# Reordering the conditioning panels, one low-part split and the squares of a chunk in the first stage of a decoder layer

**Profiler page.** How to read it: one execution, slowest core, us unless ns; L and a number is a source line. 1 busy time by engine, 2 the same in 40 slices (tenths; PEclk the granted TensorE clock), 3 DMA queues, 4 the chain that set the end, 5 groups by cost and what they waited for, 6 DMA issues and landing times.

```text
span 483.6 us, 8066 instructions; the slowest of 8 cores (472.9 to 483.6 us)
## 1 busy us (share of the span) xinstructions
PE 438.7 (91%) x3455; PEld 386.6 (80%) x3455; DVE 163.8 (34%) x322; ACT 157.9 (33%) x308; POOL 97.2 (20%) x85
## 2 busy tenths in 40 slices
PE   0547989999999999999998998999999999999995
PEld 0225858987888888888787686977999999999995
DVE  1321374601002365474654353339343111000004
ACT  2321574403203663336465252566223011000002
POOL 3240624304600330215256033000020000000000
PEclk9958899999999999999999897999999999999999
DMA  7999942799865000610053334073999999993001
GB/s 188 331 333 311 312 115 83 224 301 319 293 175 175 0 1 8 190 64 1 14 162 88 113 109 127 1 195 114 303 335 338 329 334 340 344 325 121 1 1 46
DMA packets 16229, 86.64 MB, mean 179 GB/s; under 512 B 2217, under 2 KB 6714, under 8 KB 8002
## 3 DMA queue, kind: packets, MB, share of 16 engines
q1 hardware_dynamic: 14032, 81.73, 52.7%
q0 software_dynamic: 1280, 4.20, 3.3%
q10 hardware_dynamic: 882, 0.21, 0.2%
HBM read 84.75 MB, written 1.38 MB: 178 GB/s over the span
## 4 chain that ended last, share of the span: by engine, by line
PE 76%; ACT 7%; DVE 6%; DMA 5%; issue 2%; POOL 1%; SPq 1%; another core or an unknown queue 1%; DVEq 0%; ACTq 0%
PE psum L850 12%; PE psum L1047 12%; PE psum L696 9%; PE psum L698 8%; PE psum L697 8%; DMA w_whole<-ada 5%; PE psum L901 4%; PE psum L865 3%; PE psum L702 3%; PE psum L872 2%; PE psum L779 2%; PE psum L803 2%; DVE pa_sums L1278 1%; PE psum L753 1%; ACT w_hi L1123 1%
## 5 line engine op out<-in xcount | busy, mean ns | idle before, releaser
L696 PE MATMUL psum<-w_hi,hT 128*128 128x256 f32 (+1 forms) x320 | 95.4, 298 | 2.0 <-POOL w_lo L479 1.2
L698 PE MATMUL psum<-w_hi,hT 128*128 128x256 f32 (+1 forms) x320 | 91.4, 285 | 0.2 <-issue 0.2
L697 PE MATMUL psum<-w_lo,hT 128*128 128x256 f32 (+1 forms) x320 | 91.4, 286 | 0.0
L479 POOL TENSOR_TENSOR w_lo<-w_raw,w_hi 128x1024 fp32r<-128x1024 f32 (+1 forms) x24 | 60.4, 2536 | 126.4 <-ACT w_hi L1123 126.4
L696 PEld LDWEIGHTS psum<-w_hi,hT 128*128 128x128 f32 x320 | 61.5, 192 | 12.8 <-issue 11.8
L697 PEld LDWEIGHTS psum<-w_lo,hT 128*128 128x128 f32 x320 | 61.8, 193 | 0.1
L698 PEld LDWEIGHTS psum<-w_hi,hT 128*128 128x128 f32 x320 | 61.4, 192 | 0.0
L1047 PE MATMUL psum<-hidden,w_late 128*128 128x136 f32 x512 | 59.5, 279 | 0.0
L1047 PEld LDWEIGHTS psum<-hidden,w_late 128*128 128x128 f32 x512 | 59.4, 190 | 0.0
L850 PE MATMUL psum<-h2T,w_late 128*128 128x136 f32 x448 | 52.1, 279 | 0.0
L850 PEld LDWEIGHTS psum<-h2T,w_late 128*128 128x128 f32 x448 | 52.0, 190 | 0.0
(11 more groups left out here) (264 smaller groups left out, 661.0 us busy)
## 6 DMA issues: line engine op xcount, KB each, us to landing
w_late<-wup SPq DMA_DIRECT2D x16, 1024.0 KB, 22.2
w_late<-wdown SPq DMA_DIRECT2D x16, 1024.0 KB, 17.2
w_raw<-win SPq DMA_DIRECT2D x11, 1024.0 KB, 6.5
ada_whole_g<-ada SPq DMA_DIRECT2D x5, 2048.0 KB, 11.8
ada_whole_v<-ada SPq DMA_DIRECT2D x3, 2048.0 KB, 11.5
xT_raw<-xT SPq DMA_DIRECT2D x3, 1376.0 KB, 26.0
w_whole<-ada SPq DMA_DIRECT2D x4, 1024.0 KB, 19.4
w_late<-wout SPq DMA_DIRECT2D x4, 1024.0 KB, 8.3
```

The costliest lines, as they stand in the source:

```text
L479: eng.tensor_tensor(lo[s][:, c], raw[s][:, c], hi[s][:, c], ALU.subtract).then_inc(s_lo, 1)
L696: pe.matmul(out, w_hi, x_hi, start=(k == 0), stop=False)
L697: pe.matmul(out, w_hi, x_lo, start=False, stop=False)
L698: return pe.matmul(out, w_lo, x_hi, start=False, stop=last)
```

**Old kernel.**

| what | value |
|---|---|
| time, median of 3 runs | 502.85 us (494.48 to 512.82) |
| profiled execution, its own time | 485.3 us |
| its span, slowest core (core 2) | 483.6 us |
| spans of the 8 cores | 472.9 to 483.6 us |
| TensorE busy | 438.7 us (91%) |
| VectorE, ScalarE, GpSimd busy | 163.8, 157.9, 97.2 us |
| TensorE busy in 24 to 36, 36 to 48, 48 to 60, 60 to 72 us | 5.64, 9.70, 10.78, 9.95 us of 12 |
| TensorE busy in 84 to 160 us | 76.00 of 76 us |
| granted TensorE clock in 24 to 36, 36 to 48, 48 to 60 us | 0.56, 0.87, 0.86 |
| memory traffic in 0 to 12, 12 to 24, 24 to 36, 36 to 48, 48 to 60, 60 to 72 us | 186, 333, 332, 313, 311, 122 GB/s |

**Computes.**

```python
def hybrid_layer(x, c, ...):
    mod = jax.nn.silu(c) @ w_ada + b_ada
    sh1, sc1, ga1, sh2, sc2, ga2 = [m[:, None, :] for m in jnp.split(mod, 6, axis=-1)]
    h = rms_norm(x, g_mix) * (1.0 + sc1) + sh1
    q_sb, k_sb, v_sb, q_g, k_g, v_g, r_g, a_low = split_columns(h @ w_in)
    ...
    x = x + ga1 * (jnp.concatenate([o_sb, o_g], axis=-1) @ w_out)
    h2 = rms_norm(x, g_ffn) * (1.0 + sc2) + sh2
    x = x + ga2 * (jnp.square(jax.nn.relu(h2 @ w_up)) @ w_down)
    return x, k_sb, v_sb, s_new
```

**Change tried.** Four things are changed. The steps of ada2 and ada3 stand on either side of the first half of job 0, and the first half of job 1 is cut into two quarters around `ada_turn 1`. The low part of panel K1 is made by VectorE in place of GpSimd, at the same place of the list. Job 2 runs in one piece, and the squares of the third chunk stand ahead of `sums 1` and `norm 1`. And x lies in SBUF chunk by chunk, so that a chunk is one run of 11,008 bytes in each partition in place of eight of 1,376.

```diff
 def early_script():
 
     steps = [("squares", 0), ("sums", 0), ("norm", 0), ("split", "K0")]
-    steps += [("ada", 0), ("ada", 1), ("ada_turn", 0), ("mul1", 0), ("modulate", 0), ("half_job", 0), ("half_job", 1)]
-    steps += [("ada", 2), ("ada", 3), ("ada_turn", 1), ("mul1", 1), ("modulate", -1), ("split", "K1"), ("squares", 1)]
-    steps += [("job", 0), ("job", 1), ("evac", 0), ("evac", 1), ("half_job", 2), ("sums", 1), ("norm", 1), ("job", 2), ("squares", 2), ("modulate", 1)]
+    steps += [("ada", 0), ("ada", 1), ("ada_turn", 0), ("mul1", 0), ("ada", 2), ("modulate", 0), ("half_job", 0)]
+    steps += [("ada", 3), ("first_quarter", 1), ("ada_turn", 1), ("mul1", 1), ("second_quarter", 1), ("modulate", -1), ("split", "K1"), ("squares", 1)]
+    steps += [("job", 0), ("job", 1), ("evac", 0), ("evac", 1), ("job", 2), ("squares", 2), ("sums", 1), ("norm", 1), ("modulate", 1)]
...
-    xT = at("xT_raw", [P, KD, 3, CH], F32, a_kv + NPAIR * T * 4)
+    xT = at("xT_raw", [P, 3, KD, CH], F32, a_kv + NPAIR * T * 4).rearrange("p c k t -> p k c t")
...
             for step, i in SCRIPT:
-                if step == "split":
+                if step == "split" and i != "K1":
+                    if i == "QG":
+                        lo_wait(pool, "K1", 1)
                     split_lo(pool, i)
...
                 elif step == "half_job":
                     job(i, range(KD // 2))
+                elif step == "first_quarter":
+                    job(i, range(KD // 4))
+                elif step == "second_quarter":
+                    job(i, range(KD // 4, KD // 2))
                 elif step == "job":
-                    job(i, range(KD // 2, KD) if i < 3 else range(KD))
+                    job(i, range(KD // 2, KD) if i < 2 else range(KD))
...
+                elif step == "split" and i == "K1":
+                    split_lo(dve, i)
                 elif step == "norm" and i == 0:
```

**Forecast.** TensorE's waits for h before 75 us were taken to shift the whole rest; the second start, 5.1 us earlier, contains the first's 3.8, K1 adds nothing, so 5 us, 1%, gives 497.5 us, from 486 to 507.

**After the run.** The edit saved 1.2% of the run time.

| | before | after |
|---|---|---|
| all runs, median | 495.05 us (485.21 to 512.82, 6 runs) | 478.45 us (477.66 to 482.86, 6 runs) |
| ratio | 1 | 0.9877, 95% interval 0.9833 to 0.9921 |
| profiled execution, its own time | 485.3 us | 478.17 us |
| span, slowest core | 483.6 us (core 2) | 476.4 us (core 3) |
| TensorE busy | 438.7 us | 436.2 us |

The kernel is 1.2% faster, about 6 us. The medians lie further apart than that because some of the runs of before were slow ones, of the kind in which other runs of the same kernel show a lower granted clock on one die (0.92 against 0.98), and the ratio leaves such runs out.

What follows compares the result with a forecast made beforehand.

Steps and rivals of the forecast that it cites:

- the level: Whole kernel: time forecast at 497.5 us, from 486 to 507, wide because the runs of before differ by 18 us.
- TensorE's waits before 75 us set the end: First 75 us: TensorE waits for h; from 84 us it is the limit, so earlier gains shift the whole rest.
- ada2 fits into the wait for the first h: Ahead of 35.33 us: ada2 runs in TensorE's wait, then ada3 ends near 40.7 and the turn at 42.6.
- the new order of the panels: Ada2 and ada3 at job 0: second K half starts near 45.5 in place of 49.22, about 3.8 us earlier.
- the x layout: Loads of x: contiguous x may bring the loads forward by up to 1 us.
- the second modulation would start near 59.1 us: Second chunk: third chunk's squares, ahead of the norm, end near 59; modulation starts 5.1 us earlier, containing the panels' gain.
- The K1 split is worth nothing, as its result isn't yet due: K1's low part on VectorE: some 2.5 us of work when its result isn't yet due, so no gain.
- the sum of 5: Whole kernel: gain of 5 us, 1%; TensorE reaches the fifth job's end near 69 in place of 74.
- The other side: Third chunk's x lands after 60 us, ScalarE holds back the second norm: loss of some 3 us, 506 us; no chance given.

**Why the prediction was right in direction and size, and missed the level.**

The main cause of the gain is that h of the first two chunks is ready earlier, while TensorE still waits for it; from about 70 us on the kernel after runs the same work 6.3 us ahead. Three waits were shortened, and each was tested by itself. Interleaving the condition panels with the first half jobs takes 3.0 us off the way to the second K half (alone it moved the third sums up by 3.25 us, and the kernel's time by 0.6%; undone alone it moved them back by 3.2 us). Squaring the third chunk ahead of the second norm, with job 2 in one piece and K1's low part by VectorE, takes 2.1 us. Storing x by chunks moves the first condition turn up by 1.2 us (by 1.1 us when done alone). By the kernel's time only the first of these is clear of the noise when it is the only change (ratio 0.9941, against 0.998 and 0.9975 with intervals that hold 1); the other two show in the start times.

- That TensorE's waits before 75 us set the end, and that a gain there is handed on whole, was right: the third sums came 6.28 us earlier (medians of the cores), and the time fell by 1.2% of 485, 6.0 us. On cores 4 to 7 the way from the third sums to the end was 399.5 to 399.6 us before and after. On cores 0 to 3 it is longer and less steady (404.8 to 409.5 before, 404.9 to 407.9 after), and with the panel order alone put back some 1.5 us of the gain at the third sums were lost there, for a reason that stays open.
- That ada2 fits into the wait for the first h and ada3 then waits for its load was right. Ada3's last matmuls were forecast to end near 40.7; they began at 39.87 and took 1.04. The second half of job 0 was forecast near 45.5 us and started at 45.67, but in part by luck: the new order of the panels was put at 3.8 us and took off 3.0, and the x layout, which the sum left out, brought 1.2 on top.
- That the second modulation would start near 59.1 us, because the third chunk's squares end near 59, came out near the number (58.51) by another term. The squares of the third chunk were done on ScalarE at 54.2 us and on VectorE at 55.8; it was the second norm, which ended at 58.5, that set the start. The forecast took the landing of the third chunk's x (55 us before) as fixed. It moved up: the load was issued at 22.3 us and landed at most 28.6 us later, so by 51, and ScalarE read it from 51.66 on. The forecast gave no time for the norm. An estimate from the trace of before would have: the norm's end at 60.2, less the 3.8 that the forecast put on the condition panels, plus 1.9 for the half of job 2 that now comes ahead of the sums (twelve matmuls 0.16 us apart), makes 58.3.
- "The K1 split is worth nothing, as its result isn't yet due" was wrong, the step that failed. In the shortened schedule it is due: with K1's low part alone put back on GpSimd, TensorE waited 1.26 us for it on the profiled core, and the third sums came 1.2 us later. Before the change GpSimd was done at 57.66 us and the result was needed at 58.62, when job 2's second half came behind the second sums; after the change that half starts at 53.0. The work on VectorE was put at 2.5 us and took 3.08.
- The x layout was named as up to 1 us and left out of the sum of 5; it brought 1.2 us. So the sum of 5 was short of the 6.28 by about what the layout brought, while inside it the way to the second half of job 0 was put too high (3.8 against 3.0) and the way from there to the second modulation too low (1.3, which is 5.1 less 3.8, against 2.1).
- The level was wrong: 497.5 us forecast with a low end of 486, 478.45 measured. The forecast took 1% off the median of the three runs of before, 502.85 us, of which the highest lay 18 us above the lowest; the profiled run of before took 485.3 us, and 5 us off that would have been 480. The ratio forecast, 0.989, lies in the measured interval.
- The other side, that the third chunk's x lands after 60 us and holds the norm, didn't come: ScalarE sat idle for 3.24 us ahead of the norm.

**What to carry to other kernels.**

Where an engine idles for a result and independent work with its data at hand stands behind it in the program order, put that work into the wait; look at the landing of the load first, since the new order can't be faster than that. When a stage is pulled forward, list everything that it reads and recompute when each is due under the new schedule: the low part that was made in time before was 1.3 us late for the new order. Gains of parts on one chain can depend on each other: the squares' order was worth 1.2 us at the third sums alone and 2.5 us with the other three parts in place, as alone its gain ran into the wait for GpSimd's low part.

**What was not expected of the hardware.**

The layout of a destination in SBUF alone moved the first landing. With one run of 11,008 bytes in each partition in place of eight of 1,376, the queue issued the second and third chunk's loads in 1.13 us in place of 15.78, and the first chunk's in 0.39 us in place of 0.67. Those are SyncE's rows before and after (start us, us, instruction):

```profile
0.81 0.67 SPq L562 DMA_DIRECT2D xT_raw<-xT  x1
...
23.20 15.78 SPq L562 DMA_DIRECT2D xT_raw<-xT  x2
```

```profile
0.81 0.39 SPq L562 DMA_DIRECT2D xT_raw<-xT  x1
...
21.71 1.13 SPq L562 DMA_DIRECT2D xT_raw<-xT  x2
```

In the first 4 us the slowest core moved 23 GB/s before and 158 GB/s with the layout alone. Over all cores it was 19 to 88 GB/s in the three kernels without the layout and 88 to 171 in the five with it. ScalarE started on the first chunk at 11.56 us before and at 9.35 us with the layout alone (medians of the cores). Why the start is slower with the short runs isn't shown.

The Trainium skill (DMA: Bandwidth & Descriptors, Specifications) puts the smallest transfer for line rate at 512 bytes. The runs of 1,376 bytes are above it, and once the stream ran, between 12 and 24 us, the slowest core moved 333 GB/s before the change and 331 after, which agrees (three of the other cores were at 286 to 294 after). At the start of the stream the two layouts differ all the same, and there the measurement decides.

A second point is TensorE's clock. After the change eleven of the twelve matmuls of job 0's first half ran at 2.4 GHz on the profiled core (starts mostly 0.16 us apart from 35.55 us on), right behind the sixteen condition matmuls of ada2; before the change they began after 2.8 us of idle time, at 1.2 GHz (starts 0.29 us apart). The same three microseconds before and after (us; busy us and instructions of PE, PEld, DVE, ACT, POOL; granted clock; DMA share; GB/s):

```profile
36.00:39.00 3.00, 3.00 (x12) 2.93 (x12) 0.96 (x3) 0.00 (x0) 1.13 (x1) 0.50 0.98 320
```

```profile
36.00:39.00 3.00, 2.63 (x18) 1.27 (x16) 0.07 (x1) 0.00 (x0) 0.86 (x1) 1.00 1.06 366
```

The granted clock is 0.50 before and 1.00 after. That freed about 1.1 us of TensorE (2.24 us from the first of the twelve starts to the last, in place of 3.29), and nothing came of it on this core, since ada3's second half landed only at 39.8 us. The engine fell back to 1.2 GHz for the second half of job 0, after 1.77 us of idle time. The cores differ, though: on four others the clock was up by the second matmul too, on two it rose only at the eighth, and on core 4 all twelve ran at 1.2 GHz.
